# Swapping the two attentions of a hybrid encoder layer, and moving the projections between them

**Profile.** One profiled execution on the slowest core, in us unless ns is written; L12 is line 12 of the kernel. 1 busy time (PEld: TensorE's weight loads), 2 busy tenths in 40 slices (PEclk: granted clock), 3 DMA queues, 4 the chain that ended last, 5 costly groups with the idle time before them and its releaser, 6 DMA issues.

```text
span 1223.5 us, 19443 instructions; the slowest of 8 cores (1214.1 to 1223.5 us)
## 1 busy us (share of the span) xinstructions
PE 1078.9 (88%) x6912; PEld 547.3 (45%) x6912; DVE 600.7 (49%) x937; ACT 510.9 (42%) x671; POOL 316.3 (26%) x252
## 2 busy tenths in 40 slices
PE   3999889989887577776899989999999999999994
PEld 1454455555574233333444434444444444444442
DVE  2345226364634744434284656593333333334897
ACT  3453554656565344534546685630131023002442
POOL 3445000000010000000660969492000000000677
PEclk9999998999999667656799999999999999999997
DMA  9904302020476640000300240304314040301123
GB/s 149 197 1 70 70 1 36 1 36 1 62 113 135 131 115 1 1 1 1 104 1 1 32 73 1 49 22 69 43 27 70 1 69 8 62 6 30 69 87 120
DMA packets 40812, 63.14 MB, mean 52 GB/s; under 512 B 2192, under 2 KB 28176, under 8 KB 40720
## 3 DMA queue, kind: packets, MB, share of 16 engines
q0 software_dynamic: 31760, 38.28, 21.3%
q1 hardware_dynamic: 8960, 23.63, 5.7%
HBM read 89.68 MB, written 8.39 MB: 80 GB/s over the span
## 4 chain that ended last, share of the span: by engine, by line
PE 69%; DVE 13%; ACT 8%; issue 7%; DMA 1%; DVEq 1%; POOL 0%; ACTq 0%; POOLq 0%
PE psall L706 57%; PE psall L793 3%; PE psall L918 2%; ACT arena L1015 2%; PE psall L765 2%; ACT arena L1009 2%; PE psall L773 2%; DVE psall L1261 2%; PE psall L712 1%; DMA arena<-x 1%; DVE arena L1301 1%; ACT arena L1040 1%; DVE arena L1170 1%; DVE arena L1387 1%; DVE arena L1171 1%
## 5 line engine op out<-in xcount | busy, mean ns | idle before, releaser
L706 PE MATMUL psall<-arena 128*128 128x512 bf16 (+1 forms) x3584 | 805.6, 384 | 23.5 <-DVE arena L1248 7.6
L706 PEld LDWEIGHTS psall<-arena 128*128 128x128 bf16 x3584 | 350.2, 100 | 442.4 <-issue 73.6
L1073 ACT ACTIVATE arena<-psall 128x1024 f32<-128x1024 f32 x64 | 65.2, 1023 | 300.7 <-PE psall L706 300.1
L1009 ACT ACTIVATE arena<-psall 128x1024 bf16<-128x1024 f32 (+1 forms) x144 | 131.4, 978 | 75.8 <-PE psall L765 75.6
L1362 DVE TENSOR_TENSOR arena<-arena 128x1024 bf16<-128x1024 f32 x64 | 108.1, 1701 | 109.8 <-ACT arena L1073 109.8
L1015 ACT ACTIVATE arena<-psall 128x1024 bf16<-128x1024 f32 (+3 forms) x112 | 75.7, 704 | 90.9 <-DVE psall L1261 60.8
L647 POOL TENSOR_TENSOR arena<-arena 128x1024 f32<-128x1024 f32 x32 | 82.3, 2571 | 64.5 <-ACT arena L1045 64.5
L793 PE MATMUL psall<-arena 128*128 128x129 bf16 x1088 | 81.4, 226 | 15.6 <-DVE arena L1161 11.6
L1387 DVE TENSOR_TENSOR arena<-arena,psall 128x1024 f32<-128x1024 f32 x47 | 57.3, 1219 | 70.8 <-PE psall L706 70.8
L793 PEld LDWEIGHTS psall<-arena 128*128 128x128 bf16 x1088 | 68.7, 101 | 35.2 <-issue 28.6
L649 POOL TENSOR_TENSOR arena<-arena 128x1024 f32<-128x1024 f32 x32 | 79.8, 2493 | 4.9 <-POOL arena L647 0.4
(11 more groups left out here) (119 smaller groups left out, 886.1 us busy)
## 6 DMA issues: line engine op xcount, KB each, us to landing
arena<-x SPq DMA_DIRECT2D x4, 2048.0 KB, 15.6
arena<-w_up POOLq DMA_DIRECT2D x8, 1024.0 KB, 14.4
arena<-w_down POOLq DMA_DIRECT2D x8, 1024.0 KB, 10.9
out<-arena SPq DMA_DIRECT2D x15, 512.0 KB, 2.6
arena<-w_in POOLq DMA_DIRECT2D x6, 1024.0 KB, 11.4
arena<-x POOLq DMA_DIRECT2D x16, 256.0 KB, 19.5
arena<-lnp SPq DMA_DIRECT2D x3, 1024.0 KB, 10.2
arena<-arena SPq DMA_DIRECT2D x32, 64.0 KB, 6.0
```

The lines of the kernel that those rows point to most:

```text
L706: i = e.matmul(out, lhs, rhs, start=n == 0, stop=n == len(pairs) - 1)
L1009: empties(e.activation(p[:, :, 0:w], pspair(b)[:, :, 0:w], AF.Exp, scale=0.125), it)
L1073: empties(e.activation(rl[n % 2].rearrange("p (t n) -> p t n", t=2), pspair(b), AF.Relu), it)
```

**Old kernel.**

| what | value |
|---|---|
| time, median of 3 | 1227.02 us (1226.44 to 1328.71) |
| the profiled execution | 1225.08 us |
| its span on the slowest core | 1223.5 us (all cores 1214.1 to 1223.5) |
| mean granted TensorE clock, cores 0 to 7 | 0.929 to 0.945 |
| busy: TensorE / VectorE / ScalarE / GpSimd | 1078.9 / 600.7 / 510.9 / 316.3 us |
| chain that ended last | TensorE 69%, VectorE 13%, ScalarE 8%, issue 7% |

**Computes.**

```python
def hybrid_mixer(x, positions, w_in, lam_vecs, lambda_init, subln_g, rel_bias, w_o):
    h = x @ w_in                                  # 1024 -> 3072
    qa, ka, va, qb, kb, vb = jnp.split(h, np.cumsum(IN_SPLITS)[:-1], axis=-1)   # 512 columns each
    qa = rope(qa.reshape(B, S, 4, 2, 64), positions)
    ka = rope(ka.reshape(B, S, 4, 2, 64), positions)
    ya = diff_attention(qa, ka, va.reshape(B, S, 4, 128), ...)   # softmax(s0) - lam * softmax(s1), causal by
                                                                 # chunks of 64, then rms_norm over 128
    yb = chunk_rel_attention(qb, kb, vb, rel_bias)               # 8 heads of 64: own chunk and 8 before it,
                                                                 # with a bias by clipped distance
    return concatenate([ya, yb]) @ w_o

x = layer_norm(alpha * x + hybrid_mixer(x))
x = layer_norm(alpha * x + memory_cross_attention(x, mem))       # 4 heads of 256, 256 memory tokens
x = layer_norm(alpha * x + square(relu(x @ w_up)) @ w_down)      # 4096 wide
```

**Patch.** The order of the mixer is turned round. The chunk attention's projections (`vb`, `qk` from c = 8) all stand at the front. The chunk attention comes first, and the differential attention's projections and rotary turns (`va`, `qk` below 8, `rot`) are its filling. A chunk step now may hold two key tiles side by side in one PSUM pair (`segments`), so that all five steps of a full group are 512 columns wide for each head. The differential attention is last, with blocks in the order 0 to 7; its filling is the whole of the cross-attention's weight products and the `wh` output projections. The last blocks' normalisation and transposes (`rs`, `nm`, `dt`) are put among the first units of the cross-attention. Buffers, weight order and the loads of x are placed anew to fit; x for tokens 1024 to 2047 is loaded after the last differential scores and the last differential values.

```diff
-DIFF_SEQ = [7, 0, 6, 1, 5, 2, 4, 3]
+DIFF_SEQ = list(range(8))
...
-def chunk_kts(G):
+def chunk_steps(G):
 
     if G == 0:
-        return [0, 3, 1, 2]
-    return [kt for n in range(4) for kt in (4 * G - 4 + n, 4 * G + n)]
+        return [(0,), (1, 3), (2,)]
+    return [(4 * G - 2, 4 * G - 4), (4 * G,), (4 * G - 1,), (4 * G - 3, 4 * G + 2), (4 * G + 1, 4 * G + 3)]
...
-CHUNK_UNITS = [("c", G, hp, kt) for G in range(NG) for hp in range(4) for kt in chunk_kts(G)]
-ATT = DIFF_UNITS + CHUNK_UNITS
-N_DIFF = len(DIFF_UNITS)
-
-ROPE = [(4 * half + c, G) for G in range(NG) for half in range(2) for c in range(4)]
-MASKED = [m for m in range(len(ATT)) if (ATT[m][1] == ATT[m][3] if m < N_DIFF else chunk_geom(ATT[m][1], ATT[m][3])[1] > 576)]
-BIASED = [m for m in range(N_DIFF, len(ATT)) if chunk_geom(ATT[m][1], ATT[m][3])[0] < 256]
+CHUNK_UNITS = [("c", G, hp, kts) for G in range(NG) for hp in range(4) for kts in chunk_steps(G)]
+ATT = CHUNK_UNITS + DIFF_UNITS
+N_CHUNK = len(CHUNK_UNITS)
...
+def segments(m):
+
+    out, at = [], 0
+    for kt in ATT[m][3]:
+        j0, j1 = chunk_geom(ATT[m][1], kt)
+        out.append((kt, at, j0, j1))
+        at += j1 - j0
+    return out
...
+        return [("xtr", 4 * G), ("xtr", 4 * G + 1), ("vb", 4 * G), ("xtr", 4 * G + 2), ("vb", 4 * G + 1),
+                ("xtr", 4 * G + 3), ("vb", 4 * G + 2), ("vb", 4 * G + 3)]
+
+    o += tokens(0)[:4] + [("sin",)] + tokens(0)[4:] + [("xld", t) for t in range(8, 12)] + [("lam", 1)]
+    o += tokens(1) + [("xld", t) for t in range(12, 16)]
+    o += [("qk", c, 0) for c in range(8, 12)] + tokens(2) + [("bt",)] + [("qk", c, 0) for c in range(12, 16)] + tokens(3)
+    return o + [("qk", c, G) for G in range(1, NG) for c in range(8, 16)]
...
 def fill_order():
-    d = [(("vb", t), 1.72, 0) for t in range(3, NT)]
-    for c in range(8, 16):
-        d += [(("qk", c, G), 1.72, 0) for G in range(NG)]
-    d += [(("mtr", mt), 0.45, 0) for mt in range(2)]
+    def heads(c0, G):
+        return [(("qk", c, G), 1.73, 0) for c in range(c0, c0 + 4)]
+
+    c = []
+    va = [(("va", t), 1.73, 0) for t in range(NT)]
+    c += va[:8]
+    va = va[8:]
+    for G in range(NG):
+        for n, f in enumerate(heads(0, G) + heads(4, G)):
+            c.append(f)
+            if va and n % 2:
+                c.append(va.pop(0))
+            c.append((("rot",) + f[0][1:], 0.22, 0))
+    c.append((("mld",), 0.0, 0))
+
+    d = [(("mtr", mt), 0.45, N_CHUNK + 5) for mt in range(2)]
     d += [(("km", i), 1.76, 0) for i in range(4)] + [(("vt", i), 1.76, 0) for i in range(4)]
     for h in range(4):
         d += [(("wqt", 2 * h + i), 0.45, 0) for i in range(2)] + [(("kp", h, i), 0.44, 0) for i in range(4)]
-    d += [(("vp", 0, h, mt), 0.44, 0) for h in range(4) for mt in range(2)]
-    c = [(("vp", 1, h, mt), 0.44, 0) for h in range(4) for mt in range(2)]
+    d += [(("vp", half, h, mt), 0.44, 0) for half in range(2) for h in range(4) for mt in range(2)]
     for G in range(2):
-        behind = max(m for m in range(N_DIFF, len(ATT)) if ATT[m][1] == G) + 5
+        behind = max(m for m in range(N_CHUNK, len(ATT)) if ATT[m][1] == 2 * G + 1) + 10
         wo = [(("wh", t, half), 1.75, behind) for t in range(4 * G, 4 * G + 4) for half in range(2)]
         if G == 0:
-            c += wo + [(("ln", 0, 0), 0.0, 0)] + [(("xn", 0, t), 1.0, 0) for t in range(4)]
+            d += wo + [(("ln", 0, 0), 0.0, 0)] + [(("xn", 0, t), 1.0, 0) for t in range(4)]
         else:
-            c += wo[:4] + [(("tr", 0, 0, half), 1.0, 0) for half in range(2)] + wo[4:]
-    return d, c
...
-        return 1.0 if m < N_DIFF else 0.3 + 0.0011 * (chunk_geom(ATT[m][1], ATT[m][3])[1] - chunk_geom(ATT[m][1], ATT[m][3])[0])
+        if m < N_CHUNK:
+            return 1.5 if opens(m) else 1.0
+        return 1.0 + (1.0 if closes(m) and ATT[m][1] < 4 else 0.0)
 
     fills = fill_order()
-    rates = [sum(f[1] for f in fills[0]) / sum(share(m) for m in range(N_DIFF)),
-             sum(f[1] for f in fills[1]) / sum(share(m) for m in range(N_DIFF + 16, len(ATT)))]
+    rates = [sum(f[1] for f in fills[0]) / sum(share(m) for m in range(N_CHUNK)),
+             sum(f[1] for f in fills[1]) / sum(share(m) for m in range(N_CHUNK, len(ATT)))]
...
-        if m + 2 == N_DIFF:
+        if m + 2 == N_CHUNK:
             o.extend(f[0] for f in fills[0])
             fills[0].clear()
             owed[0] = 0.0
         if m + 2 < len(ATT):
+            fill(m, 1.0)
             o.extend([("A", m + 2), ("A", m + 3)])
         if not first:
             values(m)
         values(m + 1)
...
-                        G, hp, kt = g, h, i
-                        j0, j1 = chunk_geom(G, kt)
-                        for t in range(2):
-                            rows = slice(t * 64, t * 64 + 64)
-                            j = e.matmul(PS[b + t][:, 0:j1 - j0], QKT[rows, 12 + hp, kt * 128:(kt + 1) * 128],
-                                         QKT[rows, 8 + hp, 128 * kt + j0:128 * kt + j1], start=True, stop=True)
+                        G, hp = g, h
+                        for kt, at_, j0, j1 in segments(m):
+                            for t in range(2):
+                                rows = slice(t * 64, t * 64 + 64)
+                                j = e.matmul(PS[b + t][:, at_:at_ + j1 - j0], QKT[rows, 12 + hp, kt * 128:(kt + 1) * 128],
+                                             QKT[rows, 8 + hp, 128 * kt + j0:128 * kt + j1], start=True, stop=True)
                     done(j, it)
```

More of the change, by code:

```diff
@@ L52, in chunk_geom, with masks, biases, up_to @@
     return max(0, q0 - 128 * kt), min(640, q0 + 512 - 128 * kt)
-CHUNK_UNITS = [("c", G, hp, kt) for G in range(NG) for hp in range(4) for kt in chunk_kts(G)]
-ATT = DIFF_UNITS + CHUNK_UNITS
-N_DIFF = len(DIFF_UNITS)
-ROPE = [(4 * half + c, G) for G in range(NG) for half in range(2) for c in range(4)]
-MASKED = [m for m in range(len(ATT)) if (ATT[m][1] == ATT[m][3] if m < N_DIFF else chunk_geom(ATT[m][1], ATT[m][3])[1] > 576)]
-BIASED = [m for m in range(N_DIFF, len(ATT)) if chunk_geom(ATT[m][1], ATT[m][3])[0] < 256]
+CHUNK_UNITS = [("c", G, hp, kts) for G in range(NG) for hp in range(4) for kts in chunk_steps(G)]
[8 more added lines that the diff above has]
+    return out
+def masks(m):
+    if m < N_CHUNK:
+        return [x for x in segments(m) if x[3] > 576]
+    return [None] if ATT[m][1] == ATT[m][3] else []
+def biases(m):
+    return [x for x in segments(m) if x[2] < 256] if m < N_CHUNK else []
+def up_to(m, what):
+    return sum(len(what(n)) for n in range(m + 1))
 def group_of(m):
-    return ("do",) + ATT[m][1:3] if m < N_DIFF else ("co",) + ATT[m][1:3]
+    return ("co",) + ATT[m][1:3] if m < N_CHUNK else ("do",) + ATT[m][1:3]
 def opens(m):
@@ L80, in tokens @@
     def tokens(G):
[L81 to L97, removed]
@@ L142, in fill @@
     def fill(m, part):
-        f = fills[0] if m < N_DIFF else fills[1]
+        f = fills[0] if m < N_CHUNK else fills[1]
         while f and f[0][2] <= m and owed[0] > part * f[0][1]:
+            if f[0][0][0] == "rot" and o[-1][0] == "qk":
+                break
             unit, us, _ = f.pop(0)
@@ L149, in values @@
     def values(m):
-        fill(m, 0.2 if opens(m) else 1.2)
+        fill(m, 0.2 if opens(m) else 0.7)
         o.append(("V", m))
-        owed[0] += rates[0 if m < N_DIFF else 1] * share(m)
-        if m == 96:
-            o.append(("bt",))
+        owed[0] += rates[0 if m < N_CHUNK else 1] * share(m)
         if closes(m):
@@ L178, in attention_order, with cross_order @@
         values(m + 1)
[L179 to L184, removed]
+    return o + [f[0] for f in fills[1]], [u for m in sorted(later) for u in later[m]]
+def cross_order(last_blocks):
     o = []
@@ L208, in values_around @@
         return v[:2] + between + v[2:]
-    o += affine(0, 0) + scores(0, wo[8:9], cast(0, 1) + wo[9:10] + affine(0, 1) + wo[10:12])
+    o += affine(0, 0)
+    first = scores(0, wo[8:9], cast(0, 1) + wo[9:10] + affine(0, 1) + wo[10:12])
+    for after, unit in zip((("S", 0, 1), ("S", 0, 1), ("z", 0, 0), ("z", 0, 1), ("z", 0, 2), ("z", 0, 2)), last_blocks):
+        n = first.index(after) + 1
+        while first[n][0] in ("rs", "nm", "dt"):
+            n += 1
+        first.insert(n, unit)
+    o += first
     o += values_around(0, turn(0, 1))
@@ L240 @@
 NORM3 = ["d" if t % 2 == 0 else "p" for t in range(12)] + ["p", "d", "p", "v"]
-ORDER = projection_order() + [("att",)] + attention_order() + [("pairs",)] + cross_order() + mlp_order()
+attention, last_blocks = attention_order()
+ORDER = projection_order() + [("att",)] + attention + [("pairs",)] + cross_order(last_blocks) + mlp_order()
+ROPE = [u[1:] for u in ORDER if u[0] == "rot"]
 BANK_OF = {f"b{i}": (i,) for i in range(8)}
@@ L297, in weight_tables @@
         slot[k] = cycle[(k - 16) % 5]
-    qb, kb = [u for u in ORDER if u[0] == "qk" and 8 <= u[1] < 12], [u for u in ORDER if u[0] == "qk" and u[1] >= 12]
```

(140 more changed lines are left out.)

36 lines of the change are left out of this document (12 added, 24 removed).

**Predicted.** TensorE, busy 88% of the span, was taken to bound the kernel. The two stretches were to take 374 us instead of 478, gaining 104 us, with 25 us given back: 1227 - 80 = 1147 us, range 1112 to 1188.

**Effect.** Run time went up by 4.7%.

The changed kernel takes 1284.26 us (median of 4, 1283.42 to 1286.3). The ratio is 1.0471, 95% interval 1.0446 to 1.0497. It is slower by 4.7%, some 57 us, where 80 us less was forecast.

A forecast was written before the change was run, and what follows sets the result against it.

The forecast's parts named there:

- the busy share: Both attention stretches: 322 us of full-clock TensorE work at 86% busy takes 374 us instead of 478, gaining 104 us.
- the 48 projections: Differential attention's own projections, moved into the chunk attention's gaps; almost no TensorE work was to disappear.
- the prediction's slower case: Both attention stretches: differential falls to clock 0.66 and takes 320 us, chunk 165, 485 in all; kernel about 1232 us.
- thin filling: Differential stretch: only some 65 us of filling work is left for 144 steps; part of the 25 us given back.
- longer waits for ScalarE's exponentials: Differential stretch: exponentials of 1.02 us each set a floor near 145 us, so waits grow; within the 25 us given back.
- The way to a slower time that the prediction named: Thinly filled differential stretch falls to mean clock 0.66, its roughly 210 us of TensorE work taking 320; kernel about 1232 us.

**Why the prediction was wrong.**

- **The main cause of the slowdown is GpSimd's in-order queue.** The differential attention's queries and keys go through a rotary turn after their projection: a cast on ScalarE, a second matmul, two products on VectorE and an addition on GpSimd. With the turns among the chunk steps, that addition stands in GpSimd's queue ahead of the masks of the next chunk step. It waits there for VectorE, and the matmuls of the probabilities with the values wait for the masks: 45.3 us of TensorE's idle time, in 24 waits, and the clock falls with it. With that addition alone moved one turn later, these waits came to 4.1 us, the clock of the chunk stretch rose from 0.82 to 0.94, the stretch went from 265.6 to 209 us, and the kernel from 1284.26 to 1228.63 us. That is 55.6 us, against a slowdown of some 57 us.

- **The step that failed was the busy share.** The prediction took TensorE's work in the two stretches, 322 us at full clock, and divided it by the 86% that the old differential stretch reached. The work was sized well: busy time times clock gives 326 us after (180.7 x 0.82 + 199.6 x 0.89). But 86% had been reached with plain projections as filling, whose bank one engine empties. The prediction counted the 48 projections that became the filling of the chunk stretch as if they were plain too, and put the turns behind 32 of them at nothing. Each step of a turn stands in a queue that the attention's own exponentials, biases and masks also stand in; at the front, where the turns stood before, there was no attention for them to hold up. The chunk stretch came to 180.7 us busy of 265.6, or 68%, at a clock of 0.82.

- **The sum also lost a factor.** 86% was the busy share at a granted clock of 0.96, while the 322 us are at full clock. With the clock in it the division gives some 388 us and not 374, so 14 us of the forecast gain were not there from the start.

- **That the turn as a whole is at fault in the chunk stretch, and not the chunk attention's own chain, is shown.** With the turn left out that stretch took 152 us, at 0.97 clock, where the prediction's slower case had 165. Of the 114 us between that and the 265.6 of the changed kernel, 57 go with the later addition. The remaining 57 are the rest of the turn: 37 us of idle time, 12 us of its own matmuls, and what the clock gives between 0.94 and 0.97. Even so the kernel without the turn took 1184.7 us, 38 us more than was forecast: the turn is not the whole of the miss.

- **The differential stretch was under-sized, and the reason given for it was wrong.** The forecast for both stretches, less the 165 us that its slower case gave the chunk stretch, leaves it 220 to 234 us (the windows of the result are together 12.5 us shorter than the prediction's); it took 260.8. The prediction expected thin filling and longer waits for ScalarE's exponentials. These waits hardly changed, 12.2 us against 10.6; the ones that grew, from 11.6 to 24.0 us, are for the pair of banks of the sums, which VectorE must empty. With about 42 us of extra matmuls spread over the stretch the kernel grew by 42.8 us and the idle time fell only from 61 to 57 us, so the gaps are not ones that evenly spread filling closes. Alternating long and short blocks lowered the waits for the sums to 18.0 us and left the stretch at 261.5 us on the slowest core. What sets its length stays open.

- **The way to a slower time that the prediction named did not come about, and the time was beyond it.** It had the differential stretch at a mean clock of 0.66 and 1232 us in all; the clock there was 0.89 and the kernel took 1284.26. The lower clock stayed with the chunk stretch (0.66 before, 0.82 after), and it followed TensorE's waits: when those for the masks were taken away, it rose to 0.94 and, without the turn, to 0.97.

- **The accounts close.** In the profiled spans the changed kernel is 139 us longer than the old span less the 80 us that were forecast. The two attentions took 526.4 us where 465.5 - 80 = 385.5 was forecast, 141 us more; the first stage of the cross-attention took 10 more than before, the front 11 less, as the turns had left it, and the rest 2 less.

**What to carry to other kernels.**

When work is moved into the gaps of another stage, ask which engines it passes through after TensorE, and what stands behind it in each of their queues: one small operation waiting at the head of an otherwise idle engine's queue (GpSimd was busy for 49 of 266 us) set the pace of all here. A last step of a chain, whose result is wanted only much later, can be put one unit behind in its own engine's order; here that was worth 4.3% of the kernel. A busy share taken from one stretch did not hold for another whose filling is of another kind, and it is a share at that stretch's clock.

**What the runs showed of the hardware.**

- Eight VectorE operations of 128x128 f32 with two operands from SBUF take 2.19 us by themselves, and 10.16 and 12.20 us while GpSimd runs 128x1024 additions and products one after another, each some 2.4 us; single ones were stretched from 0.34 to 2.43 us. The stretched ones end just behind a GpSimd operation (in the changed kernel at 657.87 and 660.22 us, where GpSimd's end at 657.72 and 660.07). TensorE waited 6.6 us there for such a block, at the beginning of the cross-attention. The Trainium skill, "SBUF — State Buffer", section "Who interferes with whom", says that a VectorE instruction with two SBUF inputs contends with a GpSimd instruction that reads SBUF, and that the pair of ports the two engines share is an exclusive lock. These times agree with it.

- The granted clock followed TensorE's idle time in the chunk stretch: 0.82 with 84.9 us idle of 265.6 and 0.94 with 54.0 us idle of 209, with nearly the same matmuls, and 0.97 with 17.4 us idle of 152, without the 32 matmuls of the turn. From the first to the second the stretch lost 30.9 us of idle time and, at the higher clock, 25.7 us of busy time.
